# A product-key expert layer: one gathered row per chosen expert, or every token by every expert

## The chip, the cores and the metric

The kernel runs on one core of one Trainium2 chip. Its time is device time in microseconds (us), the median of the runs shown. A core has a matrix engine (TensorE, PE in the profile, with its weight loads apart as PEld), a vector engine (VectorE, DVE), an activation engine (ScalarE, ACT), GpSimd (POOL) and SyncE (SP). All of them issue their instructions in order; SP and POOL here mostly issue transfers to 16 shared DMA engines. TensorE multiplies a stationary operand of up to 128 x 128 by a moving one of up to 512 columns and adds into one of eight PSUM banks of 128 x 512 float32. All data is float32.

## The reference

One layer of a hybrid backbone over 256 tokens of width 2048: a token mixing part (gated DeltaNet and Hyena branches), and then the channel mixing that is changed here. With `hf` the 256 modulated tokens, 8 heads, 128 keys in each half, 16384 experts and the 16 best experts for each token and head:

```
q = (hf @ wq).reshape(t, 8, 2, 128)
s = einsum('thpd,hpkd->thpk', q, subkeys)            # 128 scores in each half
top_s, top_i = top_k(s, 16)                          # best 16 keys of each half
cand_s, cand_i = all 16 x 16 sums, i0 * 128 + i1
best_s, best_j = top_k(cand_s, 16)                   # best 16 pairs
idx, gate = the 8 x 16 experts of a token, softmax of best_s in each head
act = gelu(einsum('tkd,td->tk', u_tab[idx], hf))     # exact gelu
y   = einsum('tk,tkd->td', gate * act, v_tab[idx])
out = layer_norm(ALPHA * x + g2 * y)
```

`u_tab` and `v_tab` are 16384 x 2048 each, 128 MiB (134 MB) apiece. A token uses 128 rows of each.

## The kernel before

The program is written out engine by engine, with semaphores between them (`build`). The token mixing (projections, the scans, the long convolution, branches, output projection) fills the first 2130 us and is left as it is, but for one small extra load. Then come:

- **Queries and scores.** 16 products of 2048 x 128 weights by the 256 tokens (`query`, line 906: 16 calls of TensorE, stationary 128 x 128 of weights, moving 128 x 256 of `h2T`, the tokens turned). After each pair of them 4 score products (line 922). ACT copies queries and scores out of PSUM (`q_evac`, lines 1127 and 1130).
- **Choosing.** DVE finds the best 16 keys of a half, the best 16 pairs and the indices (`pick_lists`, `pick_pairs`), nine times over one or two heads; ACT does the exponentials (`exps`, line 1137).
- **Rows.** The list `fetches` sets the order: 16 groups (a head of a half of the tokens) of 16 experts, for each one a row of `u` for every one of 128 tokens and, a group later, one of `v`. POOL issues them as 512 indirect transfers (line 1917), each 128 rows of 8 KB, into a ring of 7 and then 9 buffers. DVE multiplies each row of `u` by its token and sums (`dot_row`, line 1739); ACT takes the gelu of 16 such sums (line 1147); DVE adds half of the `v` rows into `y_acc` (`add_row`, line 1762), and TensorE adds the others by a diagonal matrix of coefficients (line 932; ACT writes the diagonals, line 1158).
- **End.** Sum, gain and layer norm on DVE (`residual_sum`, `residual_norm`) and the output transfer (line 521). For the first 128 tokens this lies inside the stream of rows, for the others behind it.

Before the rows start, ACT works in the order `q_evac(0)`, `exps(0)`, `q_evac(1)`, `q_evac(2)`, `exps(1)`, `q_evac(3)`, `gelus(0)`, and then the other four copies, so that the exponentials and the first gelu stand between copies for which TensorE waits.

A buffer for a row of the ring is 8 KB in each partition. `wring` (line 154) holds weights of 1 MB in four slots, each 128 partitions of 8 KB; SP loads them (1 MB transfers, 8 KB per partition) for all of the projections, in the same form that the change uses for its tables.

Of the kernel before, what the change touches and what calls it, by code (L numbers as in the profile page):

```python
# [21 lines left out]
U32 = mybir.dt.uint32  # L22
ALU = mybir.AluOpType
# [3 lines left out]
P = 128  # L27
# [72 lines left out]
def build(nc, a, out):  # L100

    with ExitStack() as ctx:
# [162 lines left out]
        def out_at(grp, u, t):  # L265
# [45 lines left out]
        idx = area(R0 + 30464, 2, SLOTS)  # L311
        gate = area(K0, 2, SLOTS)
        esum = area(K0 + 256, 2)
        dots = area(K0 + 260, 2, TOPK)
        gelu = area(K0 + 292, 2, TOPK)
        coef = area(K0 + 324, 2, TOPK)
        i0 = area(K0 + 400, SLOTS)
        i1 = area(K0 + 528, SLOTS)
        tf = area(K0 + 1264, 2, KT * TOPK).rearrange("p t (c n) -> p t c n", c=KT)

        y_acc = [area(R0 + 22528, D), area(WR0, D)]
        diag = area(WR0 + 2 * D, 8, P)

        ring = [area(at, D) for at in (HT0 + 4096, HT0 + 6144, R0, R0 + 2048, R0 + 16384, R0 + 18432, R0 + 26624,
                                       WR0 + D, WR0 + 3 * D)]
        RING, LATE = 7, 48

        fetches = []  # L330
        for g_ in range(2 * PH + 1):
            for e_ in range(TOPK):
                if g_ < 2 * PH:
                    fetches.append(("u", g_, e_))
                if g_:
                    fetches.append(("v", g_ - 1, e_))

        def on_pe(kind, g, e):
            return kind == "v" and e % 2 == 1 and (g > 0 or e > 8)

        choices = [(0, 0, 1), (0, 1, 1)] + [(p_ // 4, 2 * (p_ % 4), 2) for p_ in range(1, PH)]
        chosen_at = {t_ * PH + h_: p_ for p_, (t_, h0_, n_) in enumerate(choices) for h_ in range(h0_, h0_ + n_)}

        n_of = {r_: n_ for n_, r_ in enumerate(fetches)}

        used_by, buffer, fills, before = [], [], [], []
        counts, held, queue = {"row_dve": 0, "row_pe": 0}, {}, list(range(RING))
        for n_, r_ in enumerate(fetches):  # L350
            who = "row_pe" if on_pe(*r_) else "row_dve"
            counts[who] += 1
            used_by.append((who, counts[who]))
            if n_ == LATE:
                queue = list(range(RING, len(ring))) + queue
            s_ = queue.pop(0)
            queue.append(s_)
            buffer.append(s_)
            before.append(held.get(s_))
            held[s_] = n_  # L360
            fills.append(1 + sum(1 for b_ in buffer[:-1] if b_ == s_))

        def row_in(n):
            return sem(f"row_in{buffer[n]}"), 16 * fills[n]

        pe_rows = [r_ for r_ in fetches if on_pe(*r_)]
        diag_at = {r_: n_ for n_, r_ in enumerate(pe_rows)}
        last_pe = [max(diag_at[r_] for r_ in pe_rows if r_[1] // PH == t_) for t_ in range(2)]
# [7 lines left out]
        def _(sp):  # L377
# [119 lines left out]
            out_weights(2)  # L497
            sp.dma_start(xn, a["x"].rearrange("(t p) n -> p t n", p=P)).then_inc(sem("res_in"), 16)
# [15 lines left out]
            sp.wait_ge(sem("q_proj"), 4 + 16)  # L514
            sp.dma_start(ln2[:, 0, :], a["ln2_g"].partition_broadcast(P)).then_inc(sem("ln2_in"), 16)
            sp.dma_start(ln2[:, 1, :], a["ln2_b"].partition_broadcast(P)).then_inc(sem("ln2_in"), 16)
            sp.wait_ge(sem("sc_ready"), 16)
            sp.dma_start(gain2, mod_row(3)).then_inc(sem("ln2_in"), 16)
            for t in range(2):
                sp.wait_ge(sem("result"), t + 1)  # L520
                sp.dma_start(out[t * P:(t + 1) * P, :], xn[:, t, :]).then_inc(sem("out_done"), 16)
            sp.wait_ge(sem("out_done"), 32)

        @block.tensor
# [1460 lines left out]
```

## Time and profile before

| | |
|---|---|
| median of 3 runs | 3503.62 us (3502.78 to 3506.3) |
| profiled execution, first to last instruction | 3502.7 us; no time of its own is listed beside the three runs, which lie 0.1 to 3.6 us above this span |
| queries and scores | 2132.2 to 2267.1 us |
| rows, from the last score to the last sum on TensorE | 2267.1 to 3481.8 us |
| end | 3481.8 to 3502.7 us |
| read from memory in all | 927 MB, of which the 512 gathers are 512 x 1 MiB |

How to read it: the page gives the busy time of each engine, the span in 40 slices of 87.6 us, the chain of work that ended last, and groups of instructions by line.
### The profile page before, as it was taken

The numbers are of one execution on the slowest core, as the hardware profiler recorded it, in microseconds if no ns is written. First come the engines' busy times: TensorE is split into PE (matmuls) and PEld (weight loads), VectorE is DVE, ScalarE is ACT, GpSimd is POOL, SyncE is SP. The second block draws the span as 40 slices with busy tenths as digits, with TensorE's granted clock in tenths as the row PEclk, the third lists the DMA queues.
The fourth block names the chain that finished last, engine by engine and source line by source line (L and its number), as shares of the span: only waits on it lengthen the run. The fifth ranks groups of instructions, "written<-read, shape, count | busy, mean of one in ns | idle before, by whom it ended". The sixth has DMA issues, their size and how long they took to land.

```text
span 3502.7 us, 31469 instructions
## 1 busy us (share of the span) xinstructions
PE 2833.1 (81%) x10475; PEld 1775.0 (51%) x10475; DVE 2209.5 (63%) x3330; ACT 397.9 (11%) x954; POOL 983.0 (28%) x761
## 2 busy tenths in 40 slices
PE   5899999999999999788899999755555565556555
PEld 1675555556888888346678846622222222222222
DVE  1236677676998112787730035878787868887865
ACT  0222222212110000012310001100000000000000
POOL 0000111111000000102200001575666656776652
PEclk8999999999999999889999999977777777777778
DMA  9655666667545443104234685999999999999997
GB/s 407 217 174 203 234 228 223 237 232 258 183 170 179 144 158 118 37 17 170 78 133 147 238 357 213 417 418 422 422 421 421 421 421 414 422 413 422 416 421 293
DMA packets 148849, 956.09 MB, mean 273 GB/s; under 512 B 35727, under 2 KB 36016, under 8 KB 38932
## 3 DMA queue, kind: packets, MB, share of 16 engines
q0 software_dynamic: 93056, 656.69, 46.6%
q1 hardware_dynamic: 55704, 298.30, 23.6%
q8 instruction: 46, 0.75, 0.1%
q14 instruction: 43, 0.35, 0.0%
HBM read 927.49 MB, written 27.43 MB: 273 GB/s over the span
## 4 chain that ended last, share of the span: by engine, by line
PE 53%; DMA 23%; DVE 12%; issue 6%; POOL 4%; ACT 1%; DVEq 0%; SPq 0%; POOLq 0%; ACTq 0%
PE bank L585 24%; DMA arena<-peer_v_in,arena 15%; PE bank L637 14%; DMA arena<-peer_u_in,arena 5%; POOL arena L1917 4%; PE bank L932 3%; DMA arena<-w_ada_in 3%; PE bank L883 3%; DVE arena L1739 2%; PE bank L830 1%; DVE arena L1762 1%; DVE arena L1574 1%; PE bank L772 1%; PE bank L751 1%; PE bank L759 1%
## 5 line engine op out<-in xcount | busy, mean ns | idle before, releaser
L932 PE MATMUL bank<-arena 128*128 128x512 f32 x992 | 698.1, 870 | 516.6 <-DMA arena<-peer_v_in,arena 516.6
L585 PE MATMUL bank<-arena 128*128 128x256 f32 x4096 | 895.6, 380 | 11.0 <-issue 4.7
L585 PEld LDWEIGHTS bank<-arena 128*128 128x128 f32 x4096 | 777.9, 191 | 117.8 <-issue 8.9
L932 PEld LDWEIGHTS bank<-arena 128*128 128x128 f32 x992 | 268.9, 284 | 945.1 <-issue 945.0
L1739 DVE CUSTOM_DVE_ANT_0 arena<-arena 128x2048 f32<-128x2048 f32 x256 | 586.9, 2293 | 226.9 <-DMA arena<-peer_u_in,arena 204.0
L1917 POOL DMA_INDIRECT arena<-peer_u_in,arena x256 | 388.6, 1518 | 737.7 <-DVEq L1718 417.9
L637 PE MATMUL bank<-arena 128*128 128x512 f32 (+1 forms) x1536 | 556.4, 522 | 0.7 <-ACT arena L965 0.7
L1917 POOL DMA_INDIRECT arena<-peer_v_in,arena x256 | 439.3, 1716 | 152.1 <-issue 73.3
L637 PEld LDWEIGHTS bank<-arena 128*128 128x128 f32 x1536 | 290.6, 190 | 259.4 <-issue 242.4
L1762 DVE SCALAR_TENSOR_TENSOR arena<-arena 128x2048 f32<-128x2048 f32 x130 | 305.8, 2352 | 44.5 <-DMA arena<-peer_v_in,arena 38.8
L1334 DVE CUSTOM_DVE_ANT_0 arena<-arena 128x2048 f32<-128x2048 f32 x64 | 146.6, 2290 | 139.7 <-DMA arena<-w_ada_in 139.7
L1828 POOL DMA_DIRECT2D arena<-w_ada_in x64 | 34.3, 536 | 566.3 <-DVE arena L1334 432.2
L1437 DVE TENSOR_SCALAR arena<-arena 128x256 f32<-128x256 f32 (+1 forms) x48 | 16.9, 352 | 204.7 <-PE bank L720 145.8
L1409 DVE TENSOR_TENSOR arena<-arena 128x62 f32<-128x62 f32 (+30 forms) x124 | 106.6, 859 | 16.1 <-DMA arena<-beta_scr 11.9
L906 PE MATMUL bank<-arena 128*128 128x256 f32 x512 | 115.9, 388 | 0.7 <-ACT arena L1120 0.7
L883 PE MATMUL bank<-arena 128*128 128x512 f32 x256 | 110.4, 593 | 2.2 <-DVE arena L1599 1.1
L1412 DVE TENSOR_TENSOR arena<-arena 128x62 f32<-128x62 f32 (+30 forms) x124 | 106.6, 860 | 4.3
L906 PEld LDWEIGHTS bank<-arena 128*128 128x128 f32 x512 | 99.6, 196 | 15.0 <-ACT arena L1120 1.1
L1320 DVE SCALAR_TENSOR_TENSOR arena<-arena 128x256 f32<-128x256 f32 x192 | 91.8, 478 | 9.1 <-DVE arena L1318 2.3
L1147 ACT ACTIVATE arena<-arena 128x16 f32<-128x16 f32 x16 | 3.4, 216 | 690.8 <-DVE arena L1739 690.8
L883 PEld LDWEIGHTS bank<-arena 128*128 128x128 f32 x256 | 48.4, 190 | 63.8 <-issue 59.8
L1879 POOL MEMSET arena<- 128x2048 f32 x1 | 1.8, 1804 | 280.9 <-DVE arena L1439 280.9
(262 smaller groups left out, 2299.2 us busy)
## 6 DMA issues: line engine op xcount, KB each, us to landing
arena<-w_in_in SPq DMA_DIRECT2D x144, 1024.0 KB, 4.9
arena<-w_ada_in POOLq DMA_DIRECT2D x64, 1024.0 KB, 5.2
arena<-w_ada_in SPq DMA_DIRECT2D x16, 2048.0 KB, 17.3
arena<-w_branch_in SPq DMA_DIRECT2D x32, 1024.0 KB, 4.9
arena<-w_out_in SPq DMA_DIRECT2D x16, 2048.0 KB, 9.9
rec_scr<-arena POOLq DMA_DIRECT2D x16, 1024.0 KB, 4.5
arena<-rec_scr POOLq DMA_DIRECT2D x16, 1024.0 KB, 7.6
arena<-w_q_in SPq DMA_DIRECT2D x16, 1024.0 KB, 9.9
```

The costliest lines, as they stand in the source:

```text
L585: m = mm(bank[b][:, 0:SEQ], wring[:, slot, k, :], src[:, k, 0:SEQ], start=(k == 0), stop=(k == KT - 1))
L637: m = mm(bank[t][:, 0:n], wring[:, t, k, :], hT[:, k, 0:n], start=(k == 0), stop=(k == KT - 1))
L883: m = mm(bank[4 + n % 2][:, :], gT[:, s * 8 + k, t * P:(t + 1) * P], wo_ring[wo_slot[use]][:, k, :], start=(s == 0 and k == 0), stop=(s == ...
L906: m = mm(bank[c % 4][:, 0:SEQ], w[:, k, :], h2T[:, k, :], start=(k == 0), stop=(k == KT - 1))
L932: m = mm(bank[4 * t + j][:, :], diag[:, d % 8, :], ring[buffer[n]][:, j * N1:(j + 1) * N1], start=(d == 0 or d == last_pe[0] + 1), stop=(d ...
L1320: stt(a_lat, x, w(j), a_lat, ALU.mult, ALU.add).then_inc(sem("tap"), 1)
L1334: v.tensor_tensor_reduce(ada_junk, wring[:, 3].rearrange("p k n -> p (k n)"), cond_row, 1.0, 0.0, ALU.mult, ALU.add, ada_dot[:, e:e + 1]). ...
L1409: tt(tmp, m_[:, j + 1:CH, j:j + 1].broadcast_to([P, rows, j]), m_[:, j:j + 1, 0:j].broadcast_to([P, rows, j]), ALU.mult).then_inc(sem("sol ...
L1412: tt(below, below, tmp, ALU.add).then_inc(sem("solve_step"), 1)
L1739: v.tensor_tensor_reduce(junk, ring[buffer[n]], h2[:, g // PH, :], 1.0, 0.0, ALU.mult, ALU.add, dots[:, g % 2, e:e + 1]).then_inc(sem("row ...
L1762: stt(y, ring[buffer[n]], c_, y, ALU.mult, ALU.add).then_inc(sem("row_dve"), 1)
L1917: pool.indirect_dma_start(ring[buffer[n]], None, a["peer_" + kind], bass.IndirectOffsetOnAxis(ap=idx[:, g // PH, at:at + 1].bitcast(U32), ...
```

## The change

All gathers go. Both tables are read once, in order, in 128 blocks of 128 experts each, as 1 MB loads by SP into three slots (`rows_at`), and TensorE multiplies all 256 tokens by all 16384 experts:

- **Products with u** (`dot_block`, line 926): for block `j` 16 calls, stationary 128 x 128 of `u` (laid out by depth on the host), moving 128 x 256 of `h2T`. Two blocks fill a PSUM bank; ACT takes the gelu of 128 x 512 straight into `dense` (128 experts x 128 blocks x 256 tokens).
- **Choosing** is the same work, in eight pairs of heads one after the other, without gathers in between; ACT does all copies of queries first and the exponentials twice, after products 7 and 27.
- **Gates as dense planes.** After block 30 TensorE turns the indices and gates of the 256 tokens (6 transposes). For each token DVE writes two one-hot matrices (128 choices x 128 keys: the first index, and the second index times the gate), 8 instructions for a group of 4 tokens, and TensorE multiplies them (line 945, 4 calls): a 128 x 128 matrix of gates for each token. 64 groups, two behind each of the blocks 32 to 63. ACT copies them, POOL stores them to memory in 16 transfers of 1 MB and loads them back in 16 of 1 MB (runs of 512 B), ordered by block instead of by token.
- **Weighting**: DVE multiplies each block of `dense` (128 x 256) by its gates.
- **Products with v** (`value_block`, line 953): for block `j` 8 calls, stationary 128 x 128 of `dense`, moving 128 x 512 of `v`; all eight banks add up over 128 blocks. The last 8 blocks are loaded early, and TensorE does them first for the first 128 tokens and then for the others, with a signal (`y_ready`) behind each.
- The end work is cut into pieces of 512 columns, and the output goes out in four transfers.

The diff, cut to its core:

```diff
+        S0 = 18132
+        dense = area(S0, NKEYS, SEQ)
+        rows_at = [area(WR0 + n_ * D, D) for n_ in range(3)]
+        LAST = 8
+        hot = area(1152, 2, 4, 2 * NKEYS)
+        stage = [area(S0 + 96 * SEQ + n_ * D, NKEYS, TOPK) for n_ in range(2)]
+        gbuf = [area(at, D).rearrange("p (g j t) -> p g j t", g=16, j=8) for at in (1152, HT0, HT0 + D)]
+        gate_scr = dram("gate_scr", 16, P, NKEYS * TOPK)
+        GROUPS, TURNS_AT, GROUPS_AT = SEQ // 4, 15, 16
+        def groups_after(j):
+            n = 2 * (j - 2 * GROUPS_AT)
+            return range(n, n + 2) if 0 <= n < GROUPS else range(0)
+        def slot_of(n):
+            return (n + 2) % 3
...
+            sp.dma_start(iota, a["iota"]).then_inc(sem("res_in"), 16)
...
+            for j in range(NKEYS):
+                if j < 3:
+                    sp.wait_ge(sem("q_proj"), 4 + (13, 15, 16)[j])
+                else:
+                    sp.wait_ge(sem("dots"), j - 2)
+                sp.dma_start(rows_at[slot_of(j)], a["peer_uT"][j].rearrange("p k n -> p (k n)")
+                             ).then_inc(sem(f"slot_in{4 + slot_of(j)}"), 16)
+            for j in range(NKEYS - LAST):
+                n = NKEYS + j
+                if j < 3:
+                    sp.wait_ge(sem("dots"), n - 2)
+                else:
+                    sp.wait_ge(sem("vals"), j - 2)
+                sp.dma_start(rows_at[slot_of(n)], a["peer_vj"][j]).then_inc(sem(f"slot_in{4 + slot_of(n)}"), 16)
...
-            for d, r in enumerate(pe_rows):
-                n, t = n_of[r], r[1] // PH
-                pe.wait_ge(sem("diag_done"), d + 1)
-                pe.wait_ge(*row_in(n))
-                for j in range(4):
-                    m = mm(bank[4 * t + j][:, :], diag[:, d % 8, :], ring[buffer[n]][:, j * N1:(j + 1) * N1],
-                           start=(d == 0 or d == last_pe[0] + 1), stop=(d in last_pe))
-                m.then_inc(sem("row_pe"), 1)
+            def dot_block(j):
+                s, b = slot_of(j), (j // 2) % 4
+                pe.wait_ge(sem(f"slot_in{4 + s}"), 64 + 16 * (j // 3) + 16)
+                if j % 2 == 0 and j >= 8:
+                    pe.wait_ge(sem("dot_copied"), j // 2 - 3)
+                for k in range(KT):
+                    m = mm(bank[b][:, (j % 2) * SEQ:(j % 2 + 1) * SEQ], rows_at[s][:, k * P:(k + 1) * P], h2T[:, k, :],
+                           start=(k == 0), stop=(k == KT - 1))
+                m.then_inc(sem("dots"), 1)
+            def gate_group(g):
+                pe.wait_ge(sem("hot_done"), g + 1)
+                if g >= 4:
+                    pe.wait_ge(sem("g_copied"), g - 3)
...
+                for u in range(4):
+                    m = mm(bank[4 + g % 4][:, u * P:(u + 1) * P], hot[:, g % 2, u, 0:NKEYS], hot[:, g % 2, u, NKEYS:2 * NKEYS],
+                           start=True, stop=True)
+                m.then_inc(sem("gate_mm"), 1)
+            def value_block(j, tiles, rows):
+                pe.wait_ge(sem("weighted"), j + 1)
+                for t in tiles:
+                    for c in range(4):
+                        m = mm(bank[4 * t + c][:, :], dense[:, j, t * P:(t + 1) * P], rows[:, c * N1:(c + 1) * N1],
+                               start=(j == 0), stop=(j == NKEYS - 1))
+                return m
+            for j in range(NKEYS):
+                dot_block(j)
+                if j == 2 * TURNS_AT:
+                    turn_choice(0)
+                    turn_choice(1)
+                for g in groups_after(j):
+                    gate_group(g)
+            pe.wait_ge(sem("dot_copied"), NKEYS // 2)
+            pe.wait_ge(sem("g_copied"), GROUPS)
+            for j in range(NKEYS - LAST):
+                n = NKEYS + j
+                pe.wait_ge(sem(f"slot_in{4 + slot_of(n)}"), 64 + 16 * (n // 3) + 16)
+                value_block(j, (0, 1), rows_at[slot_of(n)]).then_inc(sem("vals"), 1)
+            pe.wait_ge(sem("tail_in"), 16 * LAST)
+            for t in range(2):
+                for j in range(LAST):
+                    m = value_block(NKEYS - LAST + j, (t,), tail_at[j])
+                m.then_inc(sem("y_ready"), 1)
...
+            def gelus(b):
+                act.wait_ge(sem("dots"), 2 * b + 2)
...
+                af(dense[:, 2 * b:2 * b + 2, :], bank[b % 4][:, :].rearrange("p (j t) -> p j t", j=2), ACT.Gelu
+                   ).then_inc(sem("dot_copied"), 1)
+            def gate_copy(g):
+                act.wait_ge(sem("gate_mm"), g + 1)
+                n = g // 4
+                if g % 4 == 0 and n >= 2:
+                    act.wait_ge(sem(f"g_out{n % 2}"), 16 * (n // 2))
+                af(stage[n % 2][:, :, 4 * (g % 4):4 * (g % 4) + 4].rearrange("p j t -> p t j"),
+                   bank[4 + g % 4][:, :].rearrange("p (t j) -> p t j", t=4), ACT.Copy).then_inc(sem("g_copied"), 1)
+            for h in range(PH):
                 q_evac(h)
...
+            def one_hots(g):
+                if g >= 2:
+                    dve.wait_ge(sem("gate_mm"), g - 1)
+                for u in range(4):
+                    n = 4 * g + u
+                    ts(hot[:, g % 2, u, 0:NKEYS], iota, idxT[:, 0, n:n + 1], None, ALU.is_equal)
+                    m = ts(hot[:, g % 2, u, NKEYS:2 * NKEYS], iota, idxT[:, 1, n:n + 1], idxT[:, 2, n:n + 1],
+                           ALU.is_equal, ALU.mult)
+                m.then_inc(sem("hot_done"), 1)
+            def weigh(j):
+                q = j // 8
+                if j % 8 == 0:
+                    dve.wait_ge(sem(f"g_in{q % 3}"), 16 * (q // 3) + 16)
+                if j % 2 == 0:
+                    dve.wait_ge(sem("dot_copied"), j // 2 + 1)
+                w = dense[:, j, :].rearrange("p (g t) -> p g t", g=16)
+                tt(w, w, gbuf[q % 3][:, :, j % 8, :], ALU.mult).then_inc(sem("weighted"), 1)
...
+            for n in range(16):
+                pool.wait_ge(sem("g_copied"), 4 * n + 4)
+                pool.dma_start(gate_scr[n], stage[n % 2].rearrange("p j t -> p (j t)")).then_inc(sem(f"g_out{n % 2}"), 16)
...
+            for q in range(16):
+                if q == 0:
+                    pool.wait_ge(sem("gate_mm"), GROUPS)
+                elif q < 3:
+                    pool.wait_ge(sem("dots"), NKEYS)
+                else:
+                    pool.wait_ge(sem("weighted"), 8 * (q - 3) + 8)
+                pool.dma_start(gbuf[q % 3].rearrange("p g j t -> p g (j t)"),
+                               gate_scr.rearrange("g p n -> p g n")[:, :, 8 * TOPK * q:8 * TOPK * (q + 1)]
+                               ).then_inc(sem(f"g_in{q % 3}"), 16)
```

On TensorE, behind the last queries, the program before had this (a row of the order is one call or `x` so many calls alike, with its line):

```order
L906 MATMUL bank<-arena 128x256 x32
L922 MATMUL bank<-arena 128x128 x4
L932 MATMUL bank<-arena 128x512 x496
L102 UNCONDITIONAL_BRANCH
```

So 32 calls for a pair of queries, 4 for their scores, and 496 by diagonals. On the same engine, from the last queries on, the changed program has this up to block 34:

```order
L898 MATMUL bank<-arena 128x256 x32
L914 MATMUL bank<-arena 128x128 x4
L926 MATMUL bank<-arena 128x256 x496
L934 MATMUL bank<-arena 128x128 x6
L926 MATMUL bank<-arena 128x256 x32
L945 MATMUL bank<-arena 128x128 x8
L926 MATMUL bank<-arena 128x256 x16
```

The last two rows alternate until all 64 groups are done (lines 898 and 914 are lines 906 and 922 of before). The program then ends with these:

```order
L926 MATMUL bank<-arena 128x256 x1024
L953 MATMUL bank<-arena 128x512 x1024
L102 UNCONDITIONAL_BRANCH
```

In all that is 2048 calls with `u`, 256 for the gates, 6 transposes and 1024 calls with `v`. On ACT, from the first scores on, the program before had this (line 1127 copies queries, 1130 scores, 1137 is the exponential, 1147 the gelu):

```order
L1130 ACTIVATE arena<-bank 128x2x128 [waits sc_ready] x2
L1137 ACT_TABLE_LOAD
L1137 ACTIVATE arena<-arena 128x16 [waits bdiff]
L1127 ACTIVATE arena<-bank 128x256 [waits q_proj] x2
L1130 ACTIVATE arena<-bank 128x2x128 [waits sc_ready] x2
L1127 ACTIVATE arena<-bank 128x256 [waits sc_ready,q_proj] x2
L1130 ACTIVATE arena<-bank 128x2x128 [waits sc_ready] x2
L1137 ACTIVATE arena<-arena 128x16 [waits bdiff]
L1127 ACTIVATE arena<-bank 128x256 [waits sc_ready,q_proj] x2
L1130 ACTIVATE arena<-bank 128x2x128 [waits sc_ready] x2
L1147 ACT_TABLE_LOAD
L1147 ACTIVATE arena<-arena 128x16 [waits row_dve]
```

On ACT the changed program has this at the end of the queries (1168 and 1171 are the copies, 1192 the gelu of two blocks, 1176 the exponential):

```order
L1168 ACTIVATE arena<-bank 128x256 [waits sc_ready,q_proj] x2
L1171 ACTIVATE arena<-bank 128x2x128 [waits sc_ready] x2
L1192 ACT_TABLE_LOAD [waits xn_done]
L1192 ACTIVATE arena<-bank 128x512 [waits dots] x4
L1176 ACT_TABLE_LOAD
L1176 ACTIVATE arena<-arena 128x128 [waits bdiff]
L1192 ACT_TABLE_LOAD
L1192 ACTIVATE arena<-bank 128x512 [waits dots] x10
```

The two waits on DVE's choice (`bdiff`) and the one on its first sums (`row_dve`) no longer stand between copies of queries; the waits on `bdiff` now stand between gelus.

## Rows read from the trace of the kernel before

**Rows 1.** The page's 40 slices of the span: granted clock, DMA rate.
```profile
PEclk8999999999999999889999999977777777777778
...
GB/s 407 217 174 203 234 228 223 237 232 258 183 170 179 144 158 118 37 17 170 78 133 147 238 357 213 417 418 422 422 421 421 421 421 414 422 413 422 416 421 293
```

**Rows 2.** The page's groups: line, form, count, busy us, mean ns, idle before.
```profile
L932 PE MATMUL bank<-arena 128*128 128x512 f32 x992 | 698.1, 870 | 516.6 <-DMA arena<-peer_v_in,arena 516.6
L585 PE MATMUL bank<-arena 128*128 128x256 f32 x4096 | 895.6, 380 | 11.0 <-issue 4.7
...
L883 PE MATMUL bank<-arena 128*128 128x512 f32 x256 | 110.4, 593 | 2.2 <-DVE arena L1599 1.1
```

**Rows 3.** Stretches: length, busy PE, PEld, DVE, ACT, POOL; clock, DMA share, GB/s.
```profile
2270.00:3481.80 1211.80, 698.09 (x992) 268.94 (x992) 950.20 (x1053) 62.47 (x159) 766.27 (x476) 0.75 1.01 417
...
1810.00:2005.00 195.00, 195.00 (x905) 171.67 (x904) 17.82 (x42) 0.00 (x0) 0.00 (x0) 1.00 0.51 183
...
1500.00:1600.00 100.00, 83.20 (x213) 45.15 (x212) 83.00 (x135) 9.55 (x16) 2.18 (x4) 0.88 0.15 53
```

**Rows 4.** Timeline of PE (start, us): transposes L893, queries L906, scores L922.
```profile
2130.39 1.12 PE L893 MATMUL bank<-arena 128*128 128x128 f32 x4 [0.79 <-DVE arena L1649]
...
2148.72 13.98 PE L906 MATMUL bank<-arena 128*128 128x256 f32 x64
2162.53 1.35 PE L922 MATMUL bank<-arena 128*128 128x128 f32 x8
2163.72 13.98 PE L906 MATMUL bank<-arena 128*128 128x256 f32 x64
...
2199.87 2.08 PE L922 MATMUL bank<-arena 128*128 128x128 f32 x8 [7.17 <-ACT arena L1127]
...
2265.75 1.35 PE L922 MATMUL bank<-arena 128*128 128x128 f32 x8
```

**Rows 5.** Timeline of DVE behind two successive branch products of 16 calls (L585).
```profile
1993.34 0.42 DVE L1593 TENSOR_TENSOR arena<-bank,arena 128x256 f32 x1 [6.46 <-PE bank L585]
2000.24 0.42 DVE L1597 TENSOR_TENSOR arena<-bank,arena 128x256 f32 x1 [6.48 <-PE bank L585]
```

**Rows 6.** DMA issues: count, KB each, median us to landing.
```profile
arena<-w_branch_in SPq DMA_DIRECT2D x32, 1024.0 KB, 4.9
...
rec_scr<-arena POOLq DMA_DIRECT2D x16, 1024.0 KB, 4.5
...
arena<-mod_scr SPq DMA_DIRECT2D x4, 1024.0 KB, 17.7
```

**Rows 7.** One line of DVE, L1525: duration ns min/median/max, first and last start.
```profile
L1525 DVE TENSOR_SCALAR arena<-arena x32: 266/286/537, 1650.5 to 1783.2; 128x128 f32<-128x128 f32 x32
```

**Rows 8.** Groups by form, ACT: a copy of 128 x 512 out of PSUM.
```profile
L1080 ACT ACTIVATE arena<-bank 128x512 f32<-128x512 f32 x32 | 19.1, 597 | 163.6 <-PE bank L751 145.7 <-PE bank L759 17.9
```

**Rows 9.** Timeline of DVE: first and last step of choosing for one head.
```profile
2149.34 0.49 DVE L1660 MAX8 arena<-arena 128x8 f32<-128x128 f32 x2 [9.82 <-ACT arena L1130]
...
2159.43 0.18 DVE L1722 TENSOR_TENSOR arena<-arena 128x16 f32<-128x16 f32 x1
```

**Rows 10.** Timeline of DVE in the first layer norm, pieces of 512 columns.
```profile
2119.61 0.69 DVE L1634 TENSOR_TENSOR arena<-bank,arena 128x512 f32<-128x512 f32 x1 [12.94 <-PE bank L883]
...
2121.79 0.26 DVE L1640 BATCH_NORM_AGGREGATE arena<-arena 128x2 f32<-128x24 f32 x1
...
2122.61 0.55 DVE L1646 TENSOR_SCALAR arena<-arena 128x512 f32<-128x512 f32 x1
...
2124.53 0.54 DVE L1646 TENSOR_SCALAR arena<-arena 128x512 f32<-128x512 f32 x1
```

**Rows 11.** Timeline of the end: three of the last steps on DVE and SP.
```profile
3492.35 1.34 DVE L1623 TENSOR_SCALAR arena<-arena 128x2048 f32<-128x2048 f32 x1
...
3496.06 2.29 DVE L1627 TENSOR_TENSOR arena<-arena 128x2048 f32<-128x2048 f32 x1
3498.44 0.34 SPq L521 DMA_DIRECT2D out_dram<-arena  x1
```

More of the change, by code:

```diff
@@ L325, in build @@
[L325 to L339, printed above, removed]
@@ L342, in build @@
[L342 to L361, printed above, removed]
@@ L363, in row_in @@
[L363 to L369, printed above, removed]
+        esum = area(K0 + 256, 2, PH)
+        i0 = area(K0 + 400, 2, SLOTS)
+        i1 = area(K0 + 656, 2, SLOTS)
+        tf = area(K0 + 1264, 2, KT * TOPK).rearrange("p t (c n) -> p t c n", c=KT)
+        S0 = 18132
@@ new lines, in build @@
+        assert WR0 + 3 * D <= S0 and S0 + NKEYS * SEQ <= K0
+        dense = area(S0, NKEYS, SEQ)
+        xr = area(HT0 + 2 * D, 2, D)
+        rows_at = [area(WR0 + n_ * D, D) for n_ in range(3)]
+        LAST = 8
+        tail_at = [area(S0 + n_ * D, D) for n_ in range(LAST)]
+        ln2 = area(S0 + LAST * D, 2, D)
+        gain2 = area(S0 + (LAST + 2) * D, D)
+        LN2_FREE = (LAST + 3) * D // SEQ
+        iota = area(3220, NKEYS)
+        hot = area(1152, 2, 4, 2 * NKEYS)
+        idxT = area(128, 3, SEQ)
@@ L371, in build @@
+        choices = [(t_, h0_, 2) for t_ in range(2) for h0_ in range(0, PH, 2)]
         block = ctx.enter_context(nc.Block())
@@ new lines, in _ @@
+            for h in range(PH):
+                q_evac(h)
+            for j in range(NKEYS):
+                if j % 2:
+                    gelus(j // 2)
+                if j == 2 * 3 + 1:
+                    exps(0)
+                if j == 2 * 13 + 1:
+                    exps(1)
+                if j == 2 * TURNS_AT:
+                    index_copy(0)
+                    index_copy(1)
+                for g in groups_after(j):
+                    gate_copy(g)
+            for t in range(2):
+                deviation(t)
@@ L1655, in _ @@
             u32 = lambda x: x.bitcast(U32)
-            done = 0
             def top16(rows, vals, inds, src, rep):
@@ L1788, in _ @@
-            pick_lists(0)
-            pick_pairs(0)
-            for g in range(2 * PH + 1):
-                for e in range(TOPK):
-                    if (g, e) in between:
-                        between[g, e]()
-                    if g < 2 * PH:
-                        dot_row(g, e)
-                    if g:
-                        if e == 0:
-                            make_coef(g - 1)
-                        if not on_pe("v", g - 1, e):
-                            add_row(g - 1, e)
@@ L1969, in host_layout @@
     o["subkeys"] = f(i["peer_subkeys"][0].reshape(KT, NKEYS, P).transpose(2, 0, 1))
-    for name in ("ln1_g", "ln1_b", "ln2_g", "ln2_b", "peer_u", "peer_v"):
+    o["peer_uT"] = f(i["peer_u"][0].reshape(NKEYS, NKEYS, KT, P).transpose(1, 3, 2, 0))
+    o["peer_vj"] = f(i["peer_v"][0].reshape(NKEYS, NKEYS, D).transpose(1, 0, 2))
+    o["iota"] = f(np.tile(np.arange(NKEYS, dtype=np.float32), (P, 1)))
+    for name in ("ln1_g", "ln1_b", "ln2_g", "ln2_b"):
         o[name] = f(i[name][0])
```

255 lines of the change are left out of this document (93 added, 162 removed).

## Prediction

> **What bounds the kernel now.** I read the slices first. From about 2190 us on the DMA rate stands at 413 to 422 GB/s, and the granted clock of TensorE falls to a mean of 0.7 to 0.8 [rows 1]; before that, in the projections, the rate is about half of it and the clock is full. The stretch from 2270 to 3481.8 us then says why: its DMA engines are busy all of the time, at 417 GB/s, while TensorE is busy for 698 of 1212 us and DVE for 950 [rows 3]. The groups name what TensorE waits for there: 516.6 us for rows of `v` [rows 2]. So the last 1212 us are set by the 512 gathers of 1 MiB: 537 MB at 417 GB/s are 1287 us, and the first of them run beside the queries. The 2267 us ahead of it are TensorE's, with a full clock wherever it works without a gap (195 us of 195 between 1810 and 2005 us [rows 3]).
>
> The change takes the bytes away: 268 MB of tables and 34 MB of gate planes, 302 MB, 720 us at 420 GB/s. In their place TensorE must do 2048 calls with `u` and 1024 with `v`. So the question is what one such call costs.
>
> **A call on TensorE.** The order has 32 calls in a pair of queries and 4 in their scores; the trace has 64 and 8 records for them [rows 4], and for the 496 calls by diagonals 992 [rows 2]. A float32 call is two records. A record with 256 columns follows the next after 895.6 / 4096 = 0.219 us, one with 512 columns after 110.4 / 256 = 0.431 us, both at full clock [rows 2]. A block of 16 calls is 32 records; DVE is released by two successive ones at 1993.34 and 2000.24 us [rows 5], 6.90 us apart, and a pair with its scores comes every 2163.72 - 2148.72 = 15.00 us, of which the scores take 1.19 [rows 4], so 6.905 for each query. I take 6.905 us. These products have the same shape (stationary 128 x 128 of a 1 MB weight, moving 128 x 256) as those of the change.
>
> **The change part by part**, on the time axis of the profiled execution (span 3502.7 us).
>
> Up to the queries nothing moves: the load of `iota` is 64 KB in front of one of 2 MB, for work that TensorE does not wait for.
>
> *Queries.* ACT no longer waits for DVE's choice between two copies. Before, the scores waited 7.17 us for that at 2199.87 [rows 4], and once more later. With the waits gone the pairs go on every 15.00 us from 2148.72, eight in all: 2148.72 + 7 x 15.00 = 2253.7 us, in place of 2265.75 + 1.35 = 2267.1. I take the whole 13.4 us; the bounds are 0 and 13.4.
>
> *Products with u.* 128 x 6.905 = 883.8 us. The first table load needs only slot 2, free two queries early, and one load of 1 MB lands in 4.9 us [rows 6], so the start costs nothing. Afterwards a slot is free when block j - 3 is done, and needed two blocks, 13.8 us, later: 4.9 us are covered by 8.9.
>
> *Gates on TensorE.* 64 groups of 4 calls of 128 x 128. The nearest row is the 4 calls of scores, of exactly this shape: 1.19 us to the next instruction, 1.35 at most [rows 4]. From below: a record of half the columns in half the time, 8 x 0.109 = 0.87 us. So 56 to 86 us; I take 1.19, 76.2 us. The 6 transposes: 4 took 1.12 us [rows 4], so 1.7.
>
> *What feeds them.* DVE makes 8 one-hots a group, 16 for each of the blocks 32 to 63, which then last 6.905 + 2 x 1.19 = 9.3 us. The nearest row of this form took 0.286 us in the median and 0.537 at most [rows 7]: 4.6 to 8.6 us, hidden by the 9.3, and from 0.58 us each on not. ACT in the same time copies two groups and does half a gelu of two blocks, each near 0.6 us [rows 8]: 1.5 us, hidden. Choosing: one head took 2149.34 to 2159.6, 10.3 us [rows 9], two at most 20.5; behind the last score (2253.7) come at most five pairs of heads, done by 2357, and the exponentials are done after product 27 at 2253.7 + 28 x 6.905 = 2447; TensorE wants them after block 30, at 2468. 21 us of cover, no wait.
>
> *Between the phases.* TensorE waits for the last gelu, 0.6 us, and its signals: 0.9. The first eight blocks of weights need only the first gate load, which was done long before.
>
> *Products with v.* 128 x 16 records of 512 columns x 0.431 = 883 us. DVE's weighting (0.42 us for a 128 x 256 product [rows 5]) is far below 6.9 us a block, and its later gates are needed from block 8 on, 55 us after their loads start. The slots have the same 13.8 us of cover.
>
> *End.* DVE's work on the first half lies beside TensorE's last 8 half blocks, 8 x 3.45 = 27.6 us. On the second half: 4 pieces at 2121.79 - 2119.61 = 2.18, 0.82 for the mean and the root, 4 pieces at 2124.53 - 2122.61 = 1.92 [rows 10]: 17.2 us. The output is 4.3 us more (from 3498.4 to the end at 3502.7 before, for 1 MB [rows 11]); it is half as much now, but I keep 4.3. Together 21.5, as long as the 20.9 of before.
>
> *Sum:* 2253.7 + 883.8 + 76.2 + 1.7 + 0.9 + 883 + 21.5 = 4120.8 us of span. The median of the runs stands 0.9 us above the span of before, so 4122 us, 618 slower (17.6%). In one line: the last 1236 us become 1867, because TensorE needs 6.9 us for a block that the DMA engines would bring in 2.5.
>
> **Rivals.**
>
> *One column per clock.* If a record of these long streams took one cycle a column, 0.107 us for 256 and 0.214 for 512 at 2.4 GHz, the blocks would cost half, 3.45 us, still above the 2.5 us of a load: 4122 - 442 - 442 = 3238 us, faster. It decides from about 0.140 us a record of 256 on, where 2 x 309 us are gone. The Trainium skill has this as a rule (TensorE: Matmul & The Clock Gate, "Back-to-back issue gap": N/2.4 + 2.5 ns warm, 216 ns for 512 columns); by it the sum would be near 3238. Against it: the trace has 0.219 and 0.431 us at a clock of 1.00, over 4096 and 256 records [rows 2, 3]; this is twice the rule's figure, and the rows decide. Chance 0.02.
>
> *Loads come late.* Three slots give 13.8 us. If in the stretches with gate traffic a load takes 17.7 us, as 1 MB broadcast loads did [rows 6], a block takes (17.7 + 6.9) / 3 = 8.2 us. The stores lie beside 32 blocks; the 16 reads, at 17.7 us, beside 40 more: 72 x 1.3 = 94 us. The clock would give way too: a stretch in which TensorE waited off and on had 0.88 in the mean [rows 3], and 72 x 6.9 x 0.14 = 70 us. 4215 to 4285 us. For it: runs of 512 B. Against it: only 150 to 210 GB/s are asked for, and at 183 the loads landed in 4.9 us [rows 3, 6]. Chance 0.08.
>
> *The planes' way out is late.* A stage must be stored within the next 4 groups, two blocks, 18.6 us, or ACT's copies wait, and TensorE behind them. A 1 MB store issued by POOL landed in 4.5 us [rows 6], so it decides from 18.6 on; at 30 us, 14 x 11 = 160 us, 4280. A scalar operation on 2048 columns took 1.34 us where one of two tensors took 2.29 [rows 11], so the one-hots run in a faster mode of DVE. The Trainium skill warns of that (SBUF — State Buffer, "SBUF: two separate sides", the trap of DMAs issued by GpSimd): such DVE operations lock GpSimd out of writing descriptors, and the transfer starves; by it the stores would wait for DVE's pauses. No stretch of this trace has both side by side; without it I would give 0.02. DVE pauses for at least 0.7 us of each 9.3. Chance 0.06.
>
> **How the numbers follow.** Forecast 0.83, with its own range from 4100 (gates at 0.87 us) to 4146 (gates at 1.35, no gain in the queries). One column per clock 0.02, loads late 0.08, planes late 0.06, the rest 0.01 on nothing known. The range for 8 in 10 is 4098 to 4170: it holds the forecast's own and small stalls of the two late cases. A difference within 0.2% could not be told from none. Faster 0.02, same 0.01, slower 0.97.
>
> **What would show it.** In the changed profile: two records a call; 6.9 us from block to block in both phases, with a clock of 1.00 and TensorE without waits on loads; DMA near 150 to 210 GB/s; queries ending near 2254; two groups of gates adding 2.4 us to a block; 21 us behind the last product. I am wrong if records of 256 columns come at less than 0.2 us, if TensorE waits for slots, copies or one-hots by more than some 20 us in sum, or if its clock falls in the blocks 32 to 63.

## The result and the profile after

The changed kernel takes 4097.21 us (median of 4 runs, 4094.5 to 4100.0) where the kernel before takes 3504.96 us (4 runs, 3502.78 to 3506.68): 1.1693 times as long, with a 95% interval from 1.1676 to 1.1709. The forecast was 4122 us, 25 us too high; the time lies 0.8 us below the lower end of the range, 4098 to 4170. The profiled execution took 4097.74 us, its span is 4096.2.

First the slices of the changed kernel: the busy tenths of TensorE, the granted clock, the share of the DMA engines and their rate.
```profile
PE   6999999999999988899999999999999999999998
...
PEclk8999999999999999999999999999999999999999
DMA  9646666664444212334763444444444844444551
GB/s 408 192 155 242 227 227 227 236 245 174 151 164 156 77 41 94 118 119 149 296 251 110 154 150 169 185 183 160 152 154 154 290 169 151 152 153 152 205 185 72
```
The picture of [rows 1] is turned round. The last third of the kernel before had 413 to 422 GB/s beside a clock of 0.7 to 0.8; now the rate stands mostly at 150 to 185 GB/s and the clock is full. Where DMA was the bound, TensorE is.

The same for stretches of the changed kernel, with the columns of [rows 3]: queries, products with `u` alone, with gates, behind the gates, products with `v`.
```profile
2132.20:2253.00 120.80, 120.59 (x567) 105.32 (x567) 52.36 (x189) 11.14 (x29) 0.00 (x0) 0.98 0.29 105
2254.00:2470.00 216.00, 216.00 (x1007) 190.22 (x1007) 78.12 (x317) 17.40 (x26) 0.00 (x0) 1.00 0.42 151
2480.00:2755.00 275.00, 275.00 (x1523) 248.94 (x1522) 114.93 (x496) 71.49 (x80) 8.10 (x15) 1.00 0.48 178
2760.00:3190.00 430.00, 430.00 (x1994) 378.54 (x1993) 2.77 (x8) 18.51 (x31) 1.18 (x1) 1.00 0.43 154
3197.00:4076.00 879.00, 878.96 (x2048) 389.04 (x2048) 57.45 (x146) 1.58 (x2) 17.28 (x15) 1.00 0.48 173
```
In [rows 3] TensorE was busy for 698 of 1212 us. Here its busy time is the length of every stretch. Apart from its own weight loads, which lie beside the products, no engine reaches half of that, and neither does the share of the DMA engines.

TensorE's groups from 2250 us to the end, in place of [rows 2]: the products with `u` (L926), with `v` (L953), the gates (L945).
```profile
L926 PE MATMUL bank<-arena 128*128 128x256 f32 x4096 | 889.7, 379 | 0.0
L953 PE MATMUL bank<-arena 128*128 128x512 f32 x2048 | 879.2, 592 | 0.7 <-ACT arena L1192 0.7
L945 PE MATMUL bank<-arena 128*128 128x128 f32 x512 | 62.3, 275 | 0.0
```
2048 calls with `u` are 4096 records, 1024 with `v` are 2048: two records a call. The 516.6 us that TensorE idled for rows of `v` are gone; the idle time of both phases together is 0.7 us.

The timeline of TensorE (start, us) around the first gates; L934 are the transposes of the choice.
```profile
2468.41 0.82 PE L934 MATMUL bank<-arena 128*128 128x128 f32 x6
2469.07 13.98 PE L926 MATMUL bank<-arena 128*128 128x256 f32 x64
2482.88 1.95 PE L945 MATMUL bank<-arena 128*128 128x128 f32 x16
...
2491.58 1.95 PE L945 MATMUL bank<-arena 128*128 128x128 f32 x16
```
The products with `u` begin at 2254.30, so 31 blocks take 2468.41 - 2254.30 = 214.1 us, 6.907 each. A block with two groups of gates takes 2491.58 - 2482.88 = 8.70, so a group takes (8.70 - 6.907) / 2 = 0.90. Over the 31 blocks to the last gates at 2752.38 us it is 0.893.

### The profile page after: what moved, and what is told of

It reads as the page before. It is cut to its first block, busy times and chain, and to the rows that moved or that the text cites. A ratio compares the mean times of both kernels' runs of the same rounds, so it can differ in the third digit from the quotient of the medians.

```text
span 4096.2 us, 41718 instructions
## 1 busy us (share of the span) xinstructions
PE 3957.2 (97%) x16145; PEld 2731.5 (67%) x16145; DVE 1466.8 (36%) x3290; ACT 441.6 (11%) x924; POOL 181.6 (4%) x281
## 4 chain that ended last, share of the span: by engine, by line
PE 85%; DVE 10%; DMA 3%; issue 1%; ACT 0%; POOL 0%; SPq 0%; DVEq 0%; POOLq 0%; ACTq 0%
PE bank L926 22%; PE bank L953 21%; PE bank L577 14%; PE bank L629 14%; PE bank L898 3%; DVE arena L1459 3%; DVE arena L1456 3%; PE bank L875 3%; DMA arena<-w_ada_in 2%; PE bank L945 1%; PE bank L822 1%; DVE arena L1621 1%; PE bank L764 1%; PE bank L743 1%; PE bank L751 1%
## 5 line engine op out<-in xcount | busy, mean ns | idle before, releaser
L577 PE MATMUL bank<-arena 128*128 128x256 f32 x4096 | 895.1, 380 | 11.0 <-issue 4.6
L926 PE MATMUL bank<-arena 128*128 128x256 f32 x4096 | 889.7, 379 | 0.0
L953 PE MATMUL bank<-arena 128*128 128x512 f32 x2048 | 879.2, 592 | 0.7 <-ACT arena L1192 0.7
L577 PEld LDWEIGHTS bank<-arena 128*128 128x128 f32 x4096 | 777.5, 191 | 117.7 <-issue 8.9
L926 PEld LDWEIGHTS bank<-arena 128*128 128x128 f32 x4096 | 775.6, 190 | 104.0
L953 PEld LDWEIGHTS bank<-arena 128*128 128x128 f32 x2048 | 389.0, 190 | 490.4 <-issue 489.3
L629 PEld LDWEIGHTS bank<-arena 128*128 128x128 f32 x1536 | 290.6, 190 | 259.4 <-issue 242.4
L1777 DVE TENSOR_TENSOR arena<-arena 128x256 f32<-128x256 f32 x128 | 44.3, 418 | 494.6 <-DMA arena<-gate_scr 494.6
L1381 DVE CUSTOM_DVE_ANT_0 arena<-arena 128x2048 f32<-128x2048 f32 x64 | 146.6, 2290 | 138.1 <-DMA arena<-w_ada_in 138.1
L1764 DVE TENSOR_SCALAR arena<-arena 128x128 f32<-128x128 f32 x256 | 71.6, 280 | 178.9 <-PE bank L945 160.0
L898 PE MATMUL bank<-arena 128*128 128x256 f32 x512 | 114.8, 386 | 0.7 <-ACT arena L1161 0.7
L1192 ACT ACTIVATE arena<-bank 128x512 f32<-128x512 f32 x64 | 38.2, 597 | 713.9 <-PE bank L926 713.9
L875 PE MATMUL bank<-arena 128*128 128x512 f32 x256 | 110.4, 593 | 2.2 <-DMA arena<-w_out_in 1.1
L898 PEld LDWEIGHTS bank<-arena 128*128 128x128 f32 x512 | 98.7, 194 | 14.7 <-ACT arena L1161 1.1
L875 PEld LDWEIGHTS bank<-arena 128*128 128x128 f32 x256 | 48.5, 190 | 63.7 <-issue 60.0
```

The costliest lines, as they stand in the source:

```text
L577: m = mm(bank[b][:, 0:SEQ], wring[:, slot, k, :], src[:, k, 0:SEQ], start=(k == 0), stop=(k == KT - 1))
L629: m = mm(bank[t][:, 0:n], wring[:, t, k, :], hT[:, k, 0:n], start=(k == 0), stop=(k == KT - 1))
L875: m = mm(bank[4 + n % 2][:, :], gT[:, s * 8 + k, t * P:(t + 1) * P], wo_ring[wo_slot[use]][:, k, :], start=(s == 0 and k == 0), stop=(s == ...
L898: m = mm(bank[c % 4][:, 0:SEQ], w[:, k, :], h2T[:, k, :], start=(k == 0), stop=(k == KT - 1))
L926: m = mm(bank[b][:, (j % 2) * SEQ:(j % 2 + 1) * SEQ], rows_at[s][:, k * P:(k + 1) * P], h2T[:, k, :], start=(k == 0), stop=(k == KT - 1))
L953: m = mm(bank[4 * t + c][:, :], dense[:, j, t * P:(t + 1) * P], rows[:, c * N1:(c + 1) * N1], start=(j == 0), stop=(j == NKEYS - 1))
```

## The experiments

Three theories stood against each other: A, the pace of TensorE's records sets both phases; B, the tables' way in does; C, a mixture. Two smaller questions go with them: why a group of gates took 0.89 us where the row of scores had led me to 1.19, and whether the tables can be read this way faster than the gathers. (Idle time and starts below are from the profiles, one execution each; for single runs the kernel before stood at 3505.04 us, and at 3505.85 beside the last two experiments, within 1 us of the 3504.96 above.)

### Half of the calls, all of the loads
```diff
-                for k in range(KT):
+                for k in range(KT // 2):
...
-                    for c in range(4):
+                    for c in range(2):
```

> Leaves out half of the arithmetic of both phases: 8 of the 16 calls of each block with u, and 2 of the 4 column pieces of each block with v; every load stays whole. Theory A, the records' pace on TensorE sets both phases (0.217 us per record of 256 columns with u, 0.429 with v): a block falls from 6.9 to 3.46 us in both, 442 us go with u and 440 with v, and the run takes about 3215 us (up to 3240 if the third slot no longer covers a load whole). Theory B, the tables' way in sets them, 1 MB a block: the loads are the same, so the phases stay as long and the run stays near 4097 us. Theory C, half and half (TensorE runs ahead, then waits for loads of 4.8 us): a block takes about 4.8 us, the run about 3560 us, and the profile shows waits of TensorE for SP's queue.

Measured: 3259.66 us, 838 us less for half of the records.
```profile
L953 PE MATMUL bank<-arena 128*128 128x512 f32 x1024 | 449.4, 597 | 30.4 <-DMA arena<-peer_vj_in 29.8 <-ACT arena L1192 0.7
L926 PE MATMUL bank<-arena 128*128 128x256 f32 x2048 | 447.9, 379 | 1.2 <-DMA arena<-peer_uT_in 1.2
```
The busy time of both lines halves (889.7 to 447.9, 879.2 to 449.4), and about 31 us of waits for loads come back. That is theory A; B forbids any change, and C would have been 300 us longer. It is 44 us short of A's 882, and I had allowed 25: besides the 31 of the waits, the products with `v` give back 430 us and not 440, and the end takes 23 us instead of 20, since DVE is still at the first 128 tokens, until 3238.21 us, when TensorE's shorter last blocks are done at 3235.05. At a block of 3.46 us the DMA engines are busy for 83% (2254 to 2470 us) to 88% (2780 to 3230 us) of the time, and some loads with `v` are late.

### A quarter of the calls
```diff
-                for k in range(KT):
+                for k in range(KT // 4):
...
-                    for c in range(4):
+                    for c in range(1):
```

> Leaves out three quarters of the arithmetic: 4 of 16 calls with u, 1 of 4 column pieces with v; loads stay whole. This looks for the floor under TensorE. Theory A alone would give blocks of 1.73 us and 4097 - 0.75 x (884 + 879) = 2775 us. But 1 MB at the 417 GB/s that the chip moved in the windows of before takes 2.5 us, so I expect the loads to take over: 256 blocks x 2.5 = 643 us after 2254, with the end and the gates about 2930 us (2900 to 3050), DMA near 400 GB/s in both phases, TensorE waiting for its loads at nearly each block, and a granted clock under 1.00. If loads land no faster than 4.8 us each with two under way (a block per 2.4 us) that is the same number; if only one is ever under way, 4.8 us a block, it is 3500 us.

Measured: 3098.75 us, above the range that I gave (2900 to 3050). The first two lines are TensorE's waits from 2240 us on (in total, times, longest), the others stretches as above.
```profile
PE bank L953 <- DMA arena<-peer_vj_in: 129.6, 106, 7.5
PE bank L926 <- DMA arena<-peer_uT_in: 80.8, 86, 5.4
```
```profile
2254.00:2350.00 96.00, 69.84 (x300) 51.91 (x298) 85.29 (x348) 19.94 (x28) 0.00 (x0) 1.00 0.98 370
2360.00:2460.00 100.00, 97.28 (x627) 88.36 (x626) 96.22 (x420) 60.31 (x65) 7.58 (x14) 1.00 1.00 410
2470.00:2660.00 190.00, 136.46 (x504) 99.11 (x504) 2.77 (x8) 20.39 (x33) 3.08 (x3) 0.92 0.95 363
...
2700.00:3070.00 370.00, 255.06 (x476) 87.72 (x474) 38.58 (x102) 0.29 (x1) 9.20 (x8) 0.92 0.95 368
```
```profile
2351.00 1.89 PE L926 MATMUL bank<-arena 128*128 128x256 f32 x8
...
2397.01 1.89 PE L926 MATMUL bank<-arena 128*128 128x256 f32 x8
```
Outside the blocks with gates the loads are now the bound: DMA is busy 95% to 98% of the time, and nearly all of TensorE's 192 waits for loads lie there. Its granted clock is 0.92 in the last two stretches, but 1.00 in the first, though it is idle for as large a share of it. In the blocks with gates (second row) the loads are not what it waits for: TensorE and DVE are busy for 97 and 96 of 100 us, the waits for loads from 2350 to 2470 us are 1.8 us in all, and the last two lines, 12 blocks apart, give 3.83 us a block.

The floor is higher than 256 x 2.5 us: the products with `u` start at 2253.36 and those with `v` at 2657.29, so a block takes 3.16 us in the mean, 2.79 in the first 31 blocks and 3.83 with gates. The rate is 363 to 370 GB/s outside the gates and not 417. Behind the products with `u` the planes' way back shares it; ahead of the gates no plane is under way yet, and why the rate is only 370 there stays open. From the first product to the end of the run it is now 3097.2 - 2253.4 = 844 us, against 1842 in the changed kernel, so 998 us of those are there for TensorE alone.

### Two slots instead of three
```diff
-            return (n + 2) % 3
+            return (2, 0)[n % 2]
...
-                    sp.wait_ge(sem("dots"), j - 2)
+                    sp.wait_ge(sem("dots"), j - 1)
```

> The ring of table rows has two slots instead of three, so that a load has one block (6.9 us) to land in rather than two. Theory A (loads of 4.8 us lie beside products): no wait where a load lands in under 6.9 us, the same 4097 us within 5; only the loads with v that fall beside the gates' reads (up to 10.1 us) may show a wait of 1 to 3 us each, some 16 of them, 20 to 40 us at most. Theory B (the loads are late or only just in time): each block waits; if they took the 9.9 us of the queries' weights in the kernel before, 3.0 us x 256 = 770 us more, about 4870 us.

Measured: 4116.7 us, 19 more.
```profile
PE bank L953 <- DMA arena<-peer_vj_in: 13.0, 7, 3.4
```
No wait in the whole phase of `u`, and 7 waits in that of `v`, 13.0 us; the products with `v` themselves take 885.1 us instead of 879.2. So but for 7 times TensorE finds its load landed after one block of 6.9 us; loads with `v` took 4.8 us in the median and 11.7 at most, so theory B's 9.9 us is the exception. With the third slot all of these waits are gone.

### The scores behind the next queries
```diff
-            for h in range(PH):
-                for c in (2 * h, 2 * h + 1):
+            for h in range(PH + 1):
+                for c in (2 * h, 2 * h + 1) if h < PH else ():
...
-                for c in (2 * h, 2 * h + 1):
+                for c in (2 * h - 2, 2 * h - 1) if h else ():
```

> The scores of a pair of queries are issued behind the next pair's queries, so that ScalarE's copies are long done by then; nothing else changes. Theory A (the 1.19 us that four small records of scores took in the pace of 15.00 us per pair hold a wait of about 0.3 us for ScalarE's copy of the second query): the pace falls to 14.7 us, the products with u begin 2.1 to 2.4 us sooner (about 2252.0 instead of 2254.3), and the run takes 4095 us. Theory B (1.19 us is what four such calls cost): a pace of 15.0 and 2254.3 us as it is. The choosing starts 15 us later in either, and is hidden by the first 30 blocks.

Measured: 4094.05 us, which hardly stands out from the changed kernel's own 4094.5 to 4100.0, so the timeline of TensorE decides; L898 are queries, L914 scores.
```profile
2159.58 1.05 PE L914 MATMUL bank<-arena 128*128 128x128 f32 x8
2160.47 13.98 PE L898 MATMUL bank<-arena 128*128 128x256 f32 x64
...
2175.17 13.98 PE L898 MATMUL bank<-arena 128*128 128x256 f32 x64
...
2249.62 1.16 PE L914 MATMUL bank<-arena 128*128 128x128 f32 x8 [0.75 <-ACT arena L1168]
2250.61 9.66 PE L926 MATMUL bank<-arena 128*128 128x256 f32 x44
```
The pace is 14.70 us and four calls of scores take 0.89: theory A. The changed kernel's own row shows what was hidden in 1.19. Timeline of all engines there; PEld is the load of the weights.
```profile
2163.11 1.35 PE L914 MATMUL bank<-arena 128*128 128x128 f32 x8
...
2163.31 0.38 ACT L1168 ACTIVATE arena<-bank 128x256 f32<-128x256 f32 x1 [6.52 <-PE bank L898]
2163.75 0.52 PEld L914 LDWEIGHTS bank<-arena 128*128 128x128 f32 x4 [0.22 <-ACT arena L1168]
```
The second query's copy ends at 2163.69, and the second half of the scores loads its weights only then. The wait is printed on the weight load (0.22 us), not on the matmul, whose eight records stand in one row without a gap. The gain of the phase is smaller than expected: from the first query (2129.05 here, 2131.33 in the changed kernel) to the first product with `u` it is 121.56 us against 122.97, 1.4 less, since the last pair now has no queries ahead to hide behind and waits 0.75 us. The other 2.3 of the 3.7 us between the two spans lie ahead of the queries, where nothing was changed.

### Every group of gates twice
```diff
-                for u in range(4):
+                for u in (0, 1, 2, 3) * 2:
```

> Every group of gates is multiplied twice on TensorE (the second time over the first, so the planes hold the same). Theory A (a group costs its eight records of 128 columns, 0.89 us, with nothing of VectorE or ScalarE in it): 64 x 0.89 = 57 us more, 4154 us, a pair of groups and two blocks of 15.4 us... that is, a pace of 6.91 + 4 x 0.89 = 10.47 us per block with gates where it was 8.69. Theory B (1.19 us a group as the prediction had it): 76 us more, 4173 us, a pace of 11.67. Theory C (the groups wait for VectorE's one-hots, and the second multiplication fills that wait): less than 20 us more.

Measured: 4154.69 us, 57 more than the changed kernel, the 64 x 0.89 of theory A.
```profile
2482.65 3.73 PE L945 MATMUL bank<-arena 128*128 128x128 f32 x32
...
2493.13 3.73 PE L945 MATMUL bank<-arena 128*128 128x128 f32 x32
```
A block with two doubled groups takes 2493.13 - 2482.65 = 10.48 us, as A had it. So the gates' cost is their records, nothing of DVE's or ACT's is in it, and the whole price of the gates on TensorE is 57 us of the 592.

### Tables, tokens and `dense` in bfloat16
```diff
+        rows_at = [half(WR0 + n_ * (D // 2), D) for n_ in range(SLOTN)]
...
-                sp.dma_start(rows_at[slot_of(j)], a["peer_uT"][j].rearrange("p k n -> p (k n)")
+                pool.dma_start(rows_at[slot_of(j)], a["peer_uT"][j].rearrange("p k n -> p (k n)")
...
-                    m = mm(bank[b][:, (j % 2) * SEQ:(j % 2 + 1) * SEQ], rows_at[s][:, k * P:(k + 1) * P], h2T[:, k, :],
+                    m = mm(bank[b][:, (j % 2) * SEQ:(j % 2 + 1) * SEQ], rows_at[s][:, k * P:(k + 1) * P], h2Tb[:, k, :],
```

> The version meant to beat both: the tables' rows are cast to bfloat16 on their way in (issued by GpSimd, five slots), and so are the second norm's output for the products with u, and the planes; the queries and the choosing stay as they are, and SyncE carries the gates' stores and reads. Theory A (two records a call are the price of float32 operands, and the loads are the floor that the run with a quarter of the calls showed): one record a call, a block with u of 16 x 0.108 = 1.73 us under a load of 3.2 us, so the run takes about what that run took, 3100 us (3050 to 3200), with DMA at 90% and more and TensorE waiting for POOL's queue. Theory B (a casting transfer moves at half the rate, since GpSimd writes its descriptors and each element is converted): 6.4 us a block, 256 blocks in 1640 us, about 3915 us, slower than the 3505 of before. Theory C (bfloat16 does not shorten a call): near 4097 us, with TensorE busy throughout.

The gate planes themselves stay float32, and the gates stand behind the blocks 46 to 77.

Measured: 3036.55 us (4 runs, 3033.64 to 3038.71), 0.8661 of the kernel before (3505.85 beside it; 95% interval 0.8646 to 0.8675): 13.4% less time than before, and 26% less than the changed kernel. Its groups, two lines on the gate planes (landing in the median; DVE's weighting waiting for them: us, times, longest), and TensorE's timeline in the phases of `u` and `v`:
```profile
L957 PE MATMUL bank<-arena 128*128 128x512 bf16 x1003 | 252.8, 399 | 126.4 <-DMA arena<-peer_vj_in 95.9 <-DVE arena L1781 29.5 <-issue 0.2
L930 PE MATMUL bank<-arena 128*128 128x256 bf16 x2048 | 245.5, 274 | 61.1 <-DMA arena<-peer_uT_in 61.0
```
```profile
arena<-gate_scr SPq DMA_DIRECT2D x16, 1024.0 KB, 70.7
DVE arena L1781 <- DMA arena<-gate_scr: 452.9, 16, 55.6
```
```profile
2257.50 7.15 PE L930 MATMUL bank<-arena 128*128 128x256 bf16 x64
2265.13 1.92 PE L930 MATMUL bank<-arena 128*128 128x256 bf16 x16 [0.48 <-DMA arena<-peer_uT_in]
2267.66 1.92 PE L930 MATMUL bank<-arena 128*128 128x256 bf16 x16 [0.61 <-DMA arena<-peer_uT_in]
...
2702.86 1.90 PE L957 MATMUL bank<-arena 128*128 128x512 bf16 x8 [0.78 <-DMA arena<-peer_vj_in]
2705.64 1.90 PE L957 MATMUL bank<-arena 128*128 128x512 bf16 x8 [0.88 <-DMA arena<-peer_vj_in]
```
2048 calls are 2048 records, one each (1003 of the 1024 with `v` are in the trace). While its loads are ahead, TensorE takes about 7 us for 64 calls, (7.15 - 0.274) / 63 = 0.109 us a call, where a float32 call takes 6.907 / 16 = 0.432. Then, outside the gates, it waits at each block, 0.5 us with `u` and 0.8 with `v`, for a load every 2.4 to 2.8 us: theory A, with the casting loads no slower than the plain ones (B; those came every 2.79 us ahead of the gates in the run with a quarter of the calls) and bfloat16 calls a quarter as long (C falls). It is 13 us under the range that I gave: a block with `u` takes 2.88 us in the mean, with the gates in it, where I had taken 3.2 from that run.

Not all of the waits are for loads. The reads of the gate planes, which landed in 13.5 us in the changed kernel, need 70.7 here, where the DMA engines are busy without a pause, DVE waits for them, and five times TensorE waits for DVE, 29.5 us in all. And gathers of bfloat16 rows were not tried, so the run does not say which order is the better one for that type.

## Why the prediction was right, and which term was off

The mechanism is as forecast: TensorE needs 6.9 us for a block that DMA could bring in 2.5 to 3.3 (844 / 256), and nothing else is in the way. That the time still fell 0.8 us out of the range is mainly the work of one term, the gates. The terms, in us of the profiled execution:

| term | forecast | measured |
|---|---|---|
| queries end | 2253.7 | 2254.3 |
| products with u | 883.8 | 884.1 (128 x 6.907) |
| gates on TensorE | 76.2 | 57.2 (64 x 0.893) |
| transposes | 1.7 | 0.7 |
| between the phases | 0.9 | 0.7 |
| products with v | 883 | 879.2 |
| end | 21.5 | 20.0 |
| span | 4120.8 | 4096.2 |

**Queries.** The waits for the choice between copies went, as forecast, but they were not the whole of the 13.4 us.
```profile
2219.25 1.16 PE L922 MATMUL bank<-arena 128*128 128x128 f32 x8 [2.72 <-ACT arena L1127]
2220.24 15.67 PE L906 MATMUL bank<-arena 128*128 128x256 f32 x64
```
```profile
2131.33 16.95 PE L898 MATMUL bank<-arena 128*128 128x256 f32 x64 [0.69 <-ACT arena L1161]
```
In the kernel before (the first two lines) the waits are 7.17 [rows 4] and 2.72, 9.9 us in all; the rest is slower work right behind them, such as the 15.67 us of a pair that takes 13.98 elsewhere, at a granted clock of 0.57 from 2220 to 2224 us. In the changed kernel the pairs come every 15.00 us to the end, but the first one (the last line) takes 1.45 us longer than before, at a clock of 0.50, its lower level of 1.2 GHz, from 2131.3 to 2136 us, behind transposes that came four at a time with 0.8 us of waiting between them. It began 0.87 us sooner, so the queries end 0.6 us late.

**Products with u.** Exact to 0.3 us, because the duration came from calls of the same shape with full loads beside them [rows 4, 5], not from a formula. The rule of the Trainium skill that stood as a rival (TensorE: Matmul & The Clock Gate, "Back-to-back issue gap", N/2.4 + 2.5 ns) gives an estimated 109 ns for 256 columns. The bfloat16 run has 0.109 us a call, so the trace agrees for that type; a float32 call took four times as long, in two records of 0.216 us.

**Gates: the term that was mis-sized.** I took 1.19 us a group from the row of scores [rows 4], nearest in form, and set 0.87 as the lower end. The run with late scores shows that 0.30 us of that row was a wait for a copy by ACT, which gates do not have; the doubled gates give 0.89. It is 19 of the 25 us. The lower end, worked out from columns, was the better number, and the row should have been looked at on all engines before it was used as a price. The transposes were mis-sized for another reason, the clock:
```profile
L893 PE MATMUL bank<-arena 128*128 128x128 f32 x16 | 4.3, 422 | 5.9 <-DVE arena L1649 5.9
L934 PE MATMUL bank<-arena 128*128 128x128 f32 x6 | 0.8, 273 | 0.0
```
Those of [rows 4] (first line, 2124 to 2132.1 us of the kernel before) are in flight for 422 ns each at a granted clock of 0.55, those of the choice for 273 ns at 1.00.

**Products with v.** 429.3 ns a record instead of 431, 4 us. The busy time of the row of before counts the full 593 ns of the last record ahead of each of its gaps [rows 2], so busy time over count is a little more than the pitch: 179 records of it without a gap take 76.98 us, (76.98 - 0.593) / 178 = 0.429 each.

**End.** The output is 0.5 MB and lands in 2.6 us; I had kept the 4.3 of 1 MB, and the rest is as worked out.

**What was hidden stayed hidden.** ACT's copies of the gates took 1.06 us each and not 0.6 (they write with a stride; that this is the reason was not tried), and waited for nothing but TensorE; DVE waited 160 us for TensorE between its one-hots. Neither reached the critical path: two copies and half a gelu, 2.4 us, fit into 8.7.

**The rivals.** One column per clock: the records with float32 operands did not show it. Loads late: the plain loads landed in 4.8 us in the median in both phases and in 10.1 at most, and the reads of the planes, 512 B a run, in 13.5, which nothing waits for on TensorE. Planes late: the stores that POOL issued landed in 4.3 us in the median, beside the one-hots.
```profile
arena<-peer_vj_in SPq DMA_DIRECT2D x128, 1024.0 KB, 4.8
arena<-peer_uT_in SPq DMA_DIRECT2D x126, 1024.0 KB, 4.8
gate_scr<-arena POOLq DMA_DIRECT2D x16, 1024.0 KB, 4.3
arena<-gate_scr POOLq DMA_DIRECT2D x16, 1024.0 KB, 13.5
```
The trap that the Trainium skill describes (SBUF — State Buffer, "SBUF: two separate sides") did not show: 4.3 us is no longer than the 4.5 of the stores in [rows 6]. Whether DVE was in the mode that the page means, no run here shows. The prediction had found no stretch with both side by side; there were two in the kernel before, of 1.7 us each (L1525 at 1650.51 and at 1695.56 us, beside issues by POOL), too short to tell.

So the accounts close: the span grew by 594 us; the stretch behind the queries by 606 (1235.6 us of gathers, their products and the end before, 1841.9 us of products and the end now), and the queries gave 13 back.

## What to carry to other kernels

Reading a table in order instead of gathering pays only if what then has to work through all of it is faster than the gathers: multiply calls by the duration of a call of that shape and operand type from the trace, and set it against bytes by rate. Here 3072 float32 calls with full operands cost 1763 us where the bytes cost at most 844; with bfloat16 operands the same order is bound mostly by its loads and beats the float32 gathers by 13%. And before a row is used as a price, look at the granted clock and at the weight loads and the other engines inside it: a wait can lie in a group that prints no gap.

## What the runs showed of the hardware

- DVE's steps overlap: the one-hots L1764 and L1765 last 0.28 and 0.34 us each, but start 0.20 and 0.25 us apart. Sixteen take 3.6 us (eight times 0.45), not the 5.0 that a sum of durations gives.
```profile
2483.98 0.29 DVE L1764 TENSOR_SCALAR arena<-arena 128x128 f32<-128x128 f32 x1 [10.43 <-PE bank L945]
2484.18 0.34 DVE L1765 TENSOR_SCALAR arena<-arena 128x128 f32<-128x128 f32 x1
2484.43 0.28 DVE L1764 TENSOR_SCALAR arena<-arena 128x128 f32<-128x128 f32 x1
```
- An ACT copy of 128 x 512 out of PSUM costs 597 ns with a plain output and 1056 with the transposed one of the gates:
```profile
L1206 ACT ACTIVATE arena<-bank 128x512 f32<-128x512 f32 x64 | 62.3, 1056 | 113.0 <-PE bank L945 113.0
```
- A load that casts float32 to bfloat16 on the way is no slower than a plain one: a block of 1 MB read and 0.5 MB written every 2.4 to 2.8 us, where the plain loads with a quarter of the calls came every 2.79 ahead of the gates.
